# The normed y of each chunk turned by a DMA instead of by TensorE and ScalarE, in a fused decoder layer

**Trace summary.** The page is one execution under the profiler, slowest core; times in us unless marked ns, Lnnn a source line. Parts: engine busy times, 40 slices in busy tenths (PEclk is TensorE's granted clock), DMA queues, the critical chain, the costliest instruction groups (busy, mean ns, idle before and its releaser), DMA issues.

```text
span 1110.4 us, 21222 instructions; the slowest of 8 cores (1103.4 to 1110.4 us)
## 1 busy us (share of the span) xinstructions
PE 1032.1 (93%) x6728; PEld 536.0 (48%) x6728; DVE 693.5 (62%) x1225; ACT 498.9 (45%) x851; POOL 478.0 (43%) x428
## 2 busy tenths in 40 slices
PE   1389999999999999989999999999999999999993
PEld 1134444444554545534444456555555555554561
DVE  0176956578888888864899664454445444445674
ACT  1175877667777777741433552013101310123454
POOL 2151211057776767754367640444444440012432
PEclk9998999999999999989999999999999999999996
DMA  9995443436555754368872184466565532200113
GB/s 147 243 223 93 126 111 97 112 78 108 110 103 120 143 93 83 78 153 252 224 224 71 20 136 91 99 115 131 118 128 119 123 87 39 39 4 1 77 77 151
DMA packets 94106, 126.23 MB, mean 114 GB/s; under 512 B 9952, under 2 KB 71520, under 8 KB 92336
## 3 DMA queue, kind: packets, MB, share of 16 engines
q0 software_dynamic: 18288, 49.52, 27.3%
q1 hardware_dynamic: 75712, 75.37, 23.6%
HBM read 143.62 MB, written 31.03 MB: 157 GB/s over the span
## 4 chain that ended last, share of the span: by engine, by line
PE 81%; DMA 6%; issue 4%; DVE 4%; ACT 3%; POOL 1%; ACTq 0%; DVEq 0%; SPq 0%; POOLq 0%
PE PS L36 73%; DVE s_W L1097 3%; DMA s_RG<-w_xbc 2%; PE PS L507 2%; PE PS L506 2%; DMA s_YS<-x 2%; DMA s_RG<-w_ada 2%; ACT s_W L720 1%; PE PS L681 1%; PE PS L461 1%; ACT s_U L720 1%; PE PS L458 1%; PE PS L516 1%; DMA s_RG<-w_out 1%; PE PS L523 1%
## 5 line engine op out<-in xcount | busy, mean ns | idle before, releaser
L36 PE MATMUL PS<-s_U,s_RG 128*128 128x512 bf16 (+1 forms) x1424 | 272.7, 338 | 5.8 <-DVE s_U L1094 3.3
L720 ACT ACTIVATE s_W<-PS 128x512 f32<-128x512 f32 (+5 forms) x288 | 165.3, 613 | 168.0 <-PE PS L36 124.1
L1538 POOL TENSOR_TENSOR s_W<-s_W 128x512 bf16<-128x512 f32 (+2 forms) x112 | 164.4, 1486 | 103.5 <-ACT s_W L720 93.0
L36 PE MATMUL PS<-s_YC,s_U 128*128 128x512 bf16 (+3 forms) x911 | 190.9, 346 | 4.0 <-ACT s_W L720 4.0
L1097 DVE SCALAR_TENSOR_TENSOR s_W<-PS,s_mod,s_W 128x512 f32<-128x512 f32 (+3 forms) x192 | 124.9, 659 | 110.2 <-PE PS L36 101.0
L1097 DVE SCALAR_TENSOR_TENSOR s_W<-s_W,s_vecs 128x1024 f32<-128x1024 f32 (+1 forms) x136 | 147.5, 1088 | 51.3 <-ACT s_W L720 42.4
L36 PEld LDWEIGHTS PS<-s_U,s_RG 128*128 128x128 bf16 x1424 | 115.5, 98 | 128.5 <-issue 10.2
L36 PE MATMUL PS<-s_YS,s_U 128*128 128x512 bf16 (+3 forms) x872 | 154.3, 332 | 1.9 <-DVE s_YS L1089 1.9
L720 ACT ACTIVATE s_BC<-PS 128x512 f32<-128x512 f32 (+3 forms) x81 | 41.3, 510 | 228.9 <-PE PS L36 223.7
L36 PE MATMUL PS<-s_YS,s_RG 128*128 128x512 bf16 (+3 forms) x792 | 139.0, 332 | 0.0
L1089 DVE TENSOR_TENSOR s_W<-PS,s_W 128x512 f32<-128x512 f32 (+1 forms) x161 | 103.5, 683 | 41.8 <-PE PS L36 34.9
(11 more groups left out here) (190 smaller groups left out, 1153.9 us busy)
## 6 DMA issues: line engine op xcount, KB each, us to landing
s_RG<-w_ada POOLq DMA_DIRECT2D x24, 512.0 KB, 10.3
s_W<-x SPq DMA_DIRECT2D x5, 2048.0 KB, 13.8
zd<-s_W SPq DMA_DIRECT2D x32, 256.0 KB, 2.3
s_W<-zd SPq DMA_DIRECT2D x32, 256.0 KB, 6.3
s_RG<-w_cv POOLq DMA_DIRECT2D x24, 256.0 KB, 10.3
s_YS<-sts SPq DMA_DIRECT2D x12, 512.0 KB, 6.2
yT<-s_W SPq DMA_DIRECT2D x3, 2048.0 KB, 6.3
s_RG<-sts SPq DMA_DIRECT2D x11, 512.0 KB, 7.6
```

What stands on the lines that cost most here:

```text
L36: last = pe.matmul(out, lhsT=l, rhs=m, start=(i == 0), stop=(i == len(pairs) - 1))
L720: A = lambda out, in_, func=AF.Copy, **kw: act.activation(out=out, in_=in_, func=func, **kw)
L1538: return pool.tensor_tensor(out=out, in0=in0, in1=in1, op=op)
```

**Old kernel.**

- time, median of 3 runs: 1113.82 us (1113.48 to 1114.96)
- profiled execution, its own time: 1112.03 us
- its span, slowest core: 1110.4 us
- TensorE busy: 1032.1 us (93%)
- VectorE busy: 693.5 us (62%)
- ScalarE busy: 498.9 us (45%)
- GpSimd busy: 478.0 us (43%)
- the chain that ended last: PE 81%, DMA 6%, issue 4%, DVE 4%, ACT 3%
- SyncE's queue and ScalarE's (hardware descriptors): 75.37 MB, 23.6% of 16 engines

**Reference program.**

```python
def mixer(u, ...):
    ...
    y_conv = group_rms_norm(gb * cv, conv_norm_w, CONV_GROUPS)
    ...
    y, new_state = ssd_chunked(xh, dt, a, bm, cm, ssm_state)
    y = y + xh.astype(jnp.float32) * d_skip.astype(jnp.float32)[:, None]
    y = y.reshape(b_, l_, SSM_CH) * jax.nn.silu(z.astype(jnp.float32))
    y_ssm = group_rms_norm(y, ssm_norm_w, SSM_GROUPS).astype(u.dtype)
    out = jnp.einsum('blk,kd->bld', jnp.concatenate([y_conv, y_ssm], axis=-1), w_out)
```

**Modification.** The eight transposes and ScalarE's copy are taken out. SyncE issues one DMA for each chunk, which reads `yn` and writes `YS` transposed. Whoever waited for TensorE's transposes to free `yn` now waits for that DMA to land, and whoever waited for ScalarE's copy to free bank 0 waits for the copy of `xT` alone. The output projection waits for the four chunks of its piece before its first tile. After the loop, the DMA of chunk 15 and its landing stand in SyncE's program ahead of the load of the third piece of x.

```diff
+        d_yt = [sem(f"d_yt{i}") for i in range(2)]
+        yt_in = lambda n: (d_yt[n % 2], 16 * (n // 2 + 1))
@@ cbt(c), TensorE
-                elif c < 3:
+                else:
                     pe.wait_ge(a_xt, c)
-                else:
-                    pe.wait_ge(a_ym, c - 2)
@@ TensorE
-            def yT(n):
-                pe.wait_ge(v_yn, 2 * n + 2)
-                pe.wait_ge(*((a_xt, n + 3) if n <= 13 else (a_ym, n)))
-                for kx in range(8):
-                    last = pe.transpose(out=pbb[0][:, kx * 128:(kx + 1) * 128], in_=yn[:, kx * 128:(kx + 1) * 128], identity=identb[:])
-                last.then_inc(p_yT, 1)
@@ the loop, TensorE
                 seg(c, 3)
-                if c >= 2:
-                    yT(c - 2)
@@ o_main(p, kd)
+                if kd == 0:
+                    pe.wait_ge(*yt_in(4 * p + 2))
+                    pe.wait_ge(*yt_in(4 * p + 3))
@@ behind the loop, TensorE
-            yT(14)
             for kd in range(3, 6):
                 o_main(0, kd)
-            yT(15)
@@ ln_mean(p)
-                pe.wait_ge(*((v_ce, 8 * p) if p else (a_ym, 16)))
+                pe.wait_ge(*((v_ce, 8 * p) if p else (a_xt, 16)))
@@ a_sqn_of(n, g), ScalarE
-                    act.wait_ge(p_yT, n)
+                    act.wait_ge(*yt_in(n - 1))
@@ ScalarE (and its calls, in the loop behind a_exp_of(c, 3), and for 14 and 15)
-            def a_ym_of(n):
-                act.wait_ge(p_yT, n + 1)
-                A(YSv[:, :, n * 128:(n + 1) * 128], pbb[0].rearrange("p (k t) -> p k t", t=128)).then_inc(a_ym, 1)
@@ y_norm(n, g), VectorE
-                    dve.wait_ge(p_yT, n)
+                    dve.wait_ge(*yt_in(n - 1))
@@ the loop, SyncE
+            def turn_y(n):
+                sp.wait_ge(v_yn, 2 * n + 2)
+                sp.dma_start(out=YSv[:, :, n * 128:(n + 1) * 128], in_=yn, transpose=True).then_inc(d_yt[n % 2], 16)
                 if c < 15:
                     load_segR(c + 1, 0)
+                if c >= 2:
+                    turn_y(c - 2)
+                if c < 15:
                     load_segR(c + 1, 1)
@@ behind the loop, SyncE
-            sp.wait_ge(p_yT, 16)
+            turn_y(15)
+            sp.wait_ge(*yt_in(14))
+            sp.wait_ge(*yt_in(15))
             go(Xt[2].rearrange("p k t -> p (k t)"), x_d[2], d_xin[2])
```

More of the change, by code:

```diff
@@ L162, in build_program @@
         v_smp, a_smp, p_smp = sem("v_smp"), sem("a_smp"), sem("p_smp")
[L163 to L166, removed]
+        p_g, p_h, p_b, p_q, p_po, p_cbt, p_ad, p_sg, p_xT, p_y, p_st = (
+            sem(n) for n in ("p_g", "p_h", "p_b", "p_q", "p_po", "p_cbt", "p_ad", "p_sg", "p_xT", "p_y", "p_st"))
+        a_gcs, a_bt, a_cbs, a_cB, a_exp, a_rsc, a_sqn, a_rs, a_xt, a_sqc, a_sbf = (
+            sem(n) for n in ("a_gcs", "a_bt", "a_cbs", "a_cB", "a_exp", "a_rsc", "a_sqn", "a_rs", "a_xt", "a_sqc", "a_sbf"))
         v_tA, v_pf, v_cA, v_mod, v_gb, v_yn, v_out, v_ya, v_sa, v_xw = (
@@ L952, in act_program @@
                 a_exp_of(c, 3)
-                if c >= 2:
-                    a_ym_of(c - 2)
                 a_rsq_of(a)
@@ L965, in act_program @@
             a_rs_of(14)
-            a_ym_of(14)
             act.wait_ge(v_smp, 10)
@@ L971, in act_program @@
             a_rs_of(15)
-            a_ym_of(15)
             act.wait_ge(p_smp, 1)
```

**Estimate beforehand.** The prediction took TensorE to bound the loop: 1113.8 us less 6.6 us of transposes plus 2 us lost behind the loop gave 1109.2 us. It predicted 1109.5 us, range 1105 to 1130 us.

**Outcome.** The edit cost 2.2% of the run time.

| | before | after |
|---|---|---|
| time, median | 1113.82 us | 1138.12 us |
| ratio to before, 95% interval | | 1.022 (1.0208 to 1.0233) |
| span of the profiled execution, slowest core | 1110.4 us | 1137.5 us |

The kernel is 24.3 us slower.

The account below looks back on a forecast made before the run.

Parts of the forecast that it names:

- TensorE's gain: In the loop: removing eight transposes a chunk saves TensorE 0.44 us a group, 7.0 us for 16 groups, 6.6 us net.
- the landing: In the loop: the transposing DMA is about as quick as a plain 256 KB load, 6.3 us, so no wait.
- 7.9 us of room: In the loop: from the norm's end at 394.30 to ScalarE overwriting `yn` at 402.18, for DMA issue and landing.
- a rival: In the loop: 12 us from norm to landing, ScalarE 4 us late in 14 chunks, about 1149 us; slower overall 0.30.
- ScalarE's copy is not on the path: In the loop: removing ScalarE's copy of 1.02 us a chunk gives only slack and leaves the time unchanged.
- Behind the loop: After the loop: loads of x and sample states come some 4 us later, with VectorE nearly full; loss 2 us.
- one group of transposes: Behind the loop: about one 0.44 us group stands where TensorE waits for a weight load anyway, so saves nothing.

**Why the prediction was wrong.**

**The main cause.** The DMA frees the one buffer of the normed y too late, and the next chunk's squares need it. Among GpSimd's weight loads it lands 10 to 16 us after its issue, and ScalarE was ready for the buffer 6.7 to 8.9 us after it. The loop then runs at the pace of landing, squares and norm. In passes 2 to 10 the time from one issue to the next was the landing and 6.8 to 7.6 us more, so 23.2 us behind a landing of 16.3 us, where a pass of the kernel before took 17.0 us. By these numbers, as an estimate, a landing of up to some 10 us would have cost the loop nothing, and most of the loss lies in the five even passes with landings of 13 to 16 us. Over eleven passes, from one square of ScalarE to the one eleven passes on, the slowest core needed 217.4 us, and that of the kernel before 186.7 us. With a second buffer, and the DMAs of passes 2 to 9 landing just as late, the kernel took 1119.15 us in place of 1138.12 us (ratio to before 1.0052 in place of 1.022).

**TensorE's gain: right.** It was to be 0.44 us for each group of eight transposes. In the kernel with a second buffer, an idle copy on ScalarE where its old copy stood, and a load of 6 KB that stood behind the DMA in SyncE's queue issued ahead of it, two passes last 33.0 us in place of 33.9 us, which is 0.44 us for one, and the kernel is 0.48% faster than before (ratio 0.9952, 0.9935 to 0.997). The gain exists; in the kernel as changed it was not on the path.

**The term that was mis-sized: the landing.** The prediction took a plain load of 256 KB on this queue, 6.3 us, as the measure for the DMA, held it against 7.9 us of room, and so put the wait at nothing. The room was about right. The landing was 15 to 16 us in the even passes from 2 to 8 and 10 to 11 us in the odd ones up to 9. The 6.3 us is a median over passes that differ, and the trace of the kernel before shows it. In passes 2, 4, 6 and 8, with a cast, `w_ada` and three loads of `w_cv`, those plain loads took 8.7 to 11.0 us, more than the room. In passes 3, 5, 7 and 9, without `w_cv`, they took 4.0 to 7.8 us, and in passes 11 and 13, which have `w_ada` alone, 2.7 to 3.5 us. The new DMA is issued within 3 us of a 512 KB cast, a 512 KB load of `w_ada` and, in every second pass, three loads of `w_cv`. The casts themselves land after some 6 to 8 us, the others after 9 to 13 us. Three things bear this out:
- with `w_ada` and `w_cv` cut to 8 of 128 partitions the transposing DMA landed in 5.0 to 6.1 us in the passes with the casts, and in 3.0 to 3.1 us in the four behind them;
- a plain DMA of the same bytes at the same place, which leaves the transposition out, landed after 8.7 to 15.2 us in the same passes, and the kernel took 1129.64 us (ratio 1.0158);
- in the last five passes of the loop, which have no cast, it landed in 3.1 to 6.7 us without any edit.

The prediction named a rival: a transposing DMA much slower than a plain one, 12 us to landing, ScalarE late in 14 chunks, some 3 us of it in each, about 1149 us. It has the right chain of events but the wrong reason: transposing itself is the smaller part, 0.6%. Its price was near the truth (30.7 us over eleven passes, 2.8 us each), in part by luck, as the 30.7 us also hold the long products of VectorE that are told of below. Its 1149 us lay outside the range that the prediction gave.

That transfers issued by different engines meet in the same 16 DMA engines is what the Trainium skill states (DMA: Bandwidth & Descriptors, "Issuing engines are not separate DMA queues"), and the runs with and without the loads agree with it: 16 us and 5 us for the same instruction.

**A step that failed outright: "ScalarE's copy is not on the path".** Taking 1.02 us a pass from ScalarE was to cost nothing and give slack. It costs. ScalarE serves GpSimd earlier, GpSimd's operations close up into a run of about 7 us, and VectorE's bf16 product of two SBUF tensors, which used to start in a gap of 0.3 us between them, starts inside the run in some passes and then lasts 5.7 us in place of 1.2 us. With two buffers, an idle ScalarE copy of 1.05 us put where the old one stood took the 15 products from 40.3 us to 18.6 us and the kernel from 1119.15 to 1114.09 us (ratio 1.0052 to 0.9996). Without any late DMA (the loads cut, one buffer) the 15 products took 36.3 us, against 20.1 us in the kernel before, so this loss is apart from the first. The Trainium skill (SBUF — State Buffer, "Who interferes with whom") says that a VectorE instruction with two SBUF inputs contends with a GpSimd instruction that reads SBUF; 1.2 us against 5.7 us agrees. Why the whole run of GpSimd's operations and not just the current one holds it was not tried.

**A step that was missing: who stands behind the DMA in SyncE's queue.** With two buffers, a load of 6 KB issued right behind the DMA landed 15.7 us later, and TensorE waited 2.7 us for it. Issued ahead of the DMA instead, it costs no wait, and the kernel with two buffers fell from ratio 1.0052 to 1.0026. The prediction looked at this queue only behind the loop.

**Behind the loop: another loss than the one forecast.** Some 2 us were to be given back by the later loads of x and of the sample states. They are not seen. From the moment that TensorE goes on with `w_out` loaded, just behind the loop, to the end of the span, the kernel before took 619.7 us, the kernel as changed 617.9 us, and the one with the second buffer, the idle copy and the 6 KB load moved 619.3 us. What is lost there is lost at that load itself, where the prediction counted only 0.4 us, one group of transposes. In that last kernel the load was issued 5.4 us earlier than in the kernel before, but landed after 10.4 us in place of 7.1 us. TensorE waits 7.3 us in place of 3.6 us, and of the 5.8 us by which it comes earlier 2.1 us are left. Why the load is slower there was not tried.

**The accounts.** As ratios to the kernel before: 1.022 as changed; 1.0052 with a second buffer; 1.0026 with the 6 KB load moved ahead as well, or 0.9996 with the idle copy as well; 0.9952 with all three. The latter two edits together take off 1.0%, and alone 0.26% and 0.56%. What stays open is the difference between that sum and 1.0%: with the load moved but no copy back, the products grew to 54.2 us, so the two disturbances act on each other, and that was not taken apart further.

**What to carry to other kernels.**

Before a DMA takes over work between two engines, size it by its landing at that place in the pass, beside whatever is issued within a few microseconds of it, and not by the median of its like over the whole kernel; and look at what the buffer it reads is needed for next. If the landing can exceed that room, give it a second buffer in the same edit. Time taken from an engine off the path still moves the starts of the others: look for VectorE operations with two SBUF inputs that live in a gap of GpSimd's.

**What the runs showed of the hardware.**

- A transposing DMA of 128x1024 bf16 from SBUF to SBUF landed in 3.1 us with little beside it and in up to 17.4 us among weight loads. SyncE was occupied for 1.2 to 2.8 us by its issue, against 0.60 us for a plain one.
- VectorE's bf16 product of 128x1024 with both inputs in SBUF took 1.22 us in a gap of GpSimd's work, and 5.7 us when it began inside a run of five GpSimd operations.
- In one queue a load of 6 KB issued right behind the large DMA landed 15.7 us later, within half a microsecond of that DMA.
- TensorE's granted clock was 1.00 from 236 to 480 us of the kernel before, and 0.94 in the two stretches of 60 us of the change in which TensorE was idle for 6 and 10 us. It went down behind a wait: TensorE was busy for 1.67 us of the 5 us from 315, and from 320 to 325 the granted clock was 0.50, the lower of its two levels (1.2 of 2.4 GHz). Eight matmuls of 128x512 took 3.48 us there in place of 1.89 us. Whether that cost the kernel time is not shown, since TensorE was not in the chain of the two passes shown. With the waits gone it was 1.00 again.
